# Recurrent head pairs of an RWKV layer: one unrolled block, with the next pair prepared inside the scan and the last pair's group norm inside the inverse

**Trace summary.** How to read it: one execution, slowest core, us unless ns; L and a number is a source line. 1 busy time by engine, 2 the same in 40 slices (tenths; PEclk the granted TensorE clock), 3 DMA queues, 4 the chain that set the end, 5 groups by cost and what they waited for, 6 DMA issues and landing times. The chain is left out here.

```text
span 5069.5 us, 82369 instructions
## 1 busy us (share of the span) xinstructions
PE 4149.7 (82%) x30538; PEld 3342.4 (66%) x30538; DVE 3530.1 (70%) x7070; ACT 1544.5 (30%) x2903; POOL 1767.9 (35%) x1333
## 2 busy tenths in 40 slices
PE   6768667866687559999999938888936899999995
PEld 1336544654477449999999925444935899999994
DVE  3223453355359859999999953334887899999997
ACT  1113222322221653333333321102237333333332
POOL 0011211121124115666666630001330566666665
PEclk8878778877899879999999969999978999999997
DMA  9420000000200279999999931113007999999996
GB/s 352 182 80 2 17 17 15 4 17 2 114 34 1 67 238 402 398 406 403 402 399 406 401 123 50 55 45 125 2 1 199 376 402 400 404 402 400 406 401 229
DMA packets 403142, 1062.48 MB, mean 210 GB/s; under 512 B 37159, under 2 KB 179751, under 8 KB 399656
## 3 DMA queue, kind: packets, MB, share of 16 engines
q1 hardware_dynamic: 250024, 517.18, 27.5%
q0 software_dynamic: 147456, 536.94, 26.9%
q10 hardware_dynamic: 5440, 5.24, 0.3%
HBM read 997.92 MB, written 61.31 MB: 209 GB/s over the span
## 5 line engine op out<-in xcount | busy, mean ns | idle before, releaser
L773 PE MATMUL bank<-h_parts,u_parts 128*128 128x384 f32 x6144 | 1116.9, 336 | 96.3 <-DVE u_parts L848 96.3
L773 PEld LDWEIGHTS bank<-h_parts,u_parts 128*128 128x128 f32 x6144 | 1083.1, 188 | 116.1 <-issue 96.6
L783 PE MATMUL bank<-v_parts,gg_parts 128*128 128x512 f32 x4608 | 1095.7, 391 | 0.0
L745 POOL DMA_INDIRECT u_rows<-in_u_rows,rows_idx x512 | 696.4, 1360 | 1040.4 <-DVE dots L852 665.7
L783 PEld LDWEIGHTS bank<-v_parts,gg_parts 128*128 128x128 f32 x4608 | 861.2, 188 | 170.5
L858 DVE SCALAR_TENSOR_TENSOR rows_y<-v_rows,row_scale,rows_y 128x1024 f32<-128x1024 f32 x512 | 661.0, 1292 | 29.1 <-DMA v_rows<-in_peer_v,rows_idx 13.9
L751 POOL DMA_INDIRECT v_rows<-in_peer_v,rows_idx x512 | 607.3, 1186 | 168.7 <-issue 149.6
L852 DVE CUSTOM_DVE_ANT_0 u_rows<-u_rows,rows_h 128x1024 f32<-128x1024 f32 x512 | 622.3, 1215 | 0.0
L848 DVE TENSOR_TENSOR u_parts<-hT,u_parts 128x1024 fp32r<-128x1024 f32 x260 | 316.6, 1218 | 67.8 <-ACT u_parts L821 44.2
L817 ACT ACTIVATE ge<-bank 128x384 f32<-128x384 f32 x256 | 126.1, 493 | 678.3 <-PE bank L773 609.2
L452 PE MATMUL bank<-hT,wq 128*128 128x128 f32 x2560 | 314.5, 277 | 7.8 <-PEq L60 7.8
(11 more groups left out here) (310 smaller groups left out, 5423.8 us busy)
## 6 DMA issues: line engine op xcount, KB each, us to landing
hT<-in_peer_u SPq DMA_DIRECT2D x260, 512.0 KB
yT<-in_peer_v SPq DMA_DIRECT2D x256, 512.0 KB
w_modt<-in_w_mod SPq DMA_DIRECT2D x24, 2048.0 KB, 15.4
gates<-gates_sb SPq DMA_DIRECT2D x6, 8192.0 KB, 30.5
g_in<-gates SPq DMA_DIRECT2D x256, 192.0 KB
wq<-in_peer_wq SPq DMA_DIRECT2D x32, 512.0 KB, 12.6
w_hy<-in_hy_w_in SPq DMA_DIRECT2D x9, 1536.0 KB, 6.6
w_rkv<-in_w_rkv SPq DMA_DIRECT2D x6, 1536.0 KB, 7.0
```

The source lines that it names most:

```text
L745: pool.indirect_dma_start(ug[n % GR][:, :], None, m.i["u_rows"], bass.IndirectOffsetOnAxis(ap=R.idx[:, n % 2, n // 2:n // 2 + 1], axis=0)) ...
L773: mm = pe.matmul(m.bank[j % 2][:, 0:TD], us[:, j % 2, a, k, :], hs[:, b, k, :], start=(k == 0 and i == 0), stop=(k == KD - 1 and i == 2))
L783: mm = pe.matmul(yb[t][c][:, :], gs[:, j, a, t * P:(t + 1) * P], vs[:, j % 2, b, c * BANK:(c + 1) * BANK], start=(first and i == 0), stop= ...
```

**Old kernel.**

| what | value |
|---|---|
| median of 3 runs | 5071.12 us (5065.1 to 5076.84) |
| profiled execution: its own time, its span | 5071.3 us, 5069.5 us |
| PE, DVE, ACT, POOL busy over the span | 82%, 70%, 30%, 35% |
| mean granted clock of TensorE | 0.902 |
| weights of the next pair loaded (start of each turn in the loop) | 365.6, then each 170.5 us to 1047.6 us |
| last turn, from the load of its state to the return of the tokens | 1218.0 to 1340.5 us |
| step of the last turn's scan, which has no pieces | 3.11 us |

**Reference program.**

```python
def step(s, inp):                                   # one token, one direction
    r_t, w_t, k_t, v_t, kk_t, a_t = inp
    sa = jnp.einsum('bhij,bhj->bhi', s, -kk_t)
    s = (s * w_t[:, :, None, :] + sa[..., None] * (kk_t * a_t)[:, :, None, :]
         + v_t[..., None] * k_t[:, :, None, :])
    return s, jnp.einsum('bhij,bhj->bhi', s, r_t)
...
y = ys[0] + ys[1]                                   # both directions, then a norm per head
y = ((y - mu) * lax.rsqrt(var + GN_EPS)) * gn_g + gn_b
y = (y + sum(r_h * k_bonus * r_k) * v_h) * g
```

**Change tried.** The loop and its boundaries go: six pairs stand in one block, each engine's program runs `build`, `inverse` and `scan` for pair after pair, and semaphores count upwards instead of being cleared. The decay sums, key and receptance products of the next pair stand inside the steps of the scan (VectorE and ScalarE; GpSimd's part moves to them), so receptances (AR) get two buffers and the low-rank products, the gate, the bonus sum and the four turned copies become ten chunks between the tables, in one pair of banks. The group norm of the previous pair stands between units of the inverse, its turning and that of the values at the inverse's end. The inverse keeps its lower blocks by head and turns two 128x128 blocks at once instead of eight of 64x64.

```diff
-        with nc.Fori(0, PAIRS - 1) as f:
-            turn(f, True)
-            clear(nc, s)
-        turn(PAIRS - 1, False)
+    # on each engine, in one block
+    for p in range(PAIRS):
+        build(p)
+        inverse(p)
+        scan(p)
...
+    def chunk(p, c):                                  # TensorE, ten per pair
+        pe.wait_ge(s["rk_ckd"], first_chunk(p) + c)   # the chunk before is evicted
+        if c < GATE:                                  # four turned copies, banks 6 and 7
+            for t in range(TT):
+                mm = pe.transpose(m.bank[6 + t // 4][...], BK[:, c // 2, c % 2, t * P:(t + 1) * P], m.ident[:, :])
...
+        else:                                         # gate, bonus, then low-rank products
+            lora_chunk(p + 1, c - LORA)
+    def build(p):                                     # TensorE
+        pe.wait_ge(s["rk_bk"], p + 1)
...
+        for t in range(TT):
...
+            if 2 * t < chunks(p):
+                chunk(p, 2 * t)
+            if t + 1 < TT:
+                lower(p, t + 1)
+            if t + 2 < TT:
+                tables(p, t + 2)
+            if 2 * t + 1 < chunks(p):
+                chunk(p, 2 * t + 1)
+    def lower(p, t):                                  # lower blocks with the heads on the partitions
...
+                    mm = pe.matmul(m.bank[5][rows(h), CH * q:CH * q + CH], BK[rows(h), d, 0, at:at + CH], AR[p % 2][rows(h), d, t, 0, rows(b)], ...)
...
-    def turned(u, b, q):
-        return pe.matmul(m.bank[u % 2][rows(b), CH * q:CH * q + CH], XT[rows(b), u % TT, q, :], eye[rows(b), :], ...)
+    def turned(p, u, d):
+        return pe.transpose(m.bank[u % 2][:, P * d:P * d + P], XT[:, u % TT, 2 * d:2 * d + 2, :].rearrange("p a b -> p (a b)"), m.ident[:, :])
...
+    # TensorE, inverse, unit 24
+    values_over(p)                                    # five turnings of the values
+    outputs_over(p - 1)                               # five turnings of the last pair's output
...
+    # VectorE, inverse, behind unit n
+    if n == 2: mix(p, VALUE)
+    if n == 6: both_directions(p - 1)
+    if n == 8: means(p - 1)
+    if n == 10: centre(p - 1)
+    if n == 12: squares(p - 1)
+    if n == 14: variances(p - 1)
+    if n == 20: scaled(p - 1)
...
+    # VectorE, scan, step n, between Um and the new state (q is the next pair)
+    if n == 1: decay_forward_before(q)
+    if n == 2: decay_backward_with(q)
+    if n == 5: faded_keys(q, 0)
+    if n == 7 or n == 8: inverse_norm(q, 0 if n == 7 else 3)
+    if n == 9: bonus_product(q)
+    # and behind the new state
+    if n == 0: gated(p - 1); decay_forward(q)
+    if n == 1: decay_backward(q)
+    if n == 2: bonus_values(p)
+    if n == 3: mix(q, KEY)
+    if n == 4: key_direction(q); rated_keys(q)
+    if n == 5: faded_keys(q, 1); bonus_sum(q)
+    if n == 6: mix(q, RECEPTANCE)
+    if n == 7: inverse_norm(q, 1); inverse_norm(q, 2); receptances(q, 0)
+    if n == 8: inverse_norm(q, 4); unit_keys(q); receptances(q, 1)
+    if n == 9: removals(q)
+    def removals(p):                                  # six products of 128x640
+        for d in range(2):
+            ins = dve.tensor_tensor(sa[:, d], sa[:, d], kk[:, :], ALU.mult)
+        for d in range(2):
+            dve.tensor_tensor(AR[p % 2][:, d, :, 0, :], tiles(kk[:, :]), tiles(exc[:, d]), ALU.mult)
+        link(ins)
+        for d in range(2):
+            ins = dve.tensor_tensor(BK[:, d, 0], sa[:, d], cum[:, d], ALU.mult)
+        ins.then_inc(s["rk_bk"], 1)
...
+    # ScalarE, scan, step n, between Zs and Y
+    if n == 1: fades(p + 1, 0)                        # table of exponentials, four activations
+    if n == 2: key_rates(p + 1); early(p + 1, KEY)
+    if n == 3: fades(p + 1, 1)
+    if n == 5: early(p + 1, RECEPTANCE)
+    if n == 6: early(p + 1, NORM)
+    if n == 9: early(p + 1, VALUE)
```

More of the change, by code:

```diff
@@ L1049, in rwkv_pairs, with home @@
[L1049 to L1053, removed]
+        G = buf(ctx, nc, "tables", P, TT, 4, 4, CH)
+        work = buf(ctx, nc, "work", P, 8 * T)
+        def home(shapes):
+            taken, views = 0, []
+            for shape in shapes:
+                n = int(np.prod(shape))
+                names = "abcd"[:len(shape)]
+                views.append(work[:, taken:taken + n].rearrange(f"p ({' '.join(names)}) -> p {' '.join(names)}", **dict(zip(names, shape))))
+                taken += n
+            return views
@@ L1070, in rwkv_pairs @@
+        gT = buf(ctx, nc, "gT", P, 2, T)
+        bonus = buf(ctx, nc, "bonus", P, 2, T)
+        wend = buf(ctx, nc, "wend", P, 2, 2, T // CH)
         xs = m.x[:, :, :].rearrange("p a b -> p (a b)")
         half = TT * D // 2
-        AR = xs[:, 0:half].rearrange("p (d t j n) -> p d t j n", d=2, t=TT, j=2)
+        turns = dict(d=2, t=TT, j=2)
+        AR = [xs[:, 0:half].rearrange("p (d t j n) -> p d t j n", **turns),
+              buf(ctx, nc, "AR", P, half)[:, :].rearrange("p (d t j n) -> p d t j n", **turns)]
@@ L1107, in rwkv_pairs @@
[L1107 to L1161, removed]
@@ L1176, in early_square, with tiles @@
[L1176 to L1183, removed]
+        def tiles(x):
+            return x.rearrange("p (t n) -> p t n", n=P)
@@ new lines, in rwkv_pairs @@
+        STEPS = [(1, 0), (0, 0), (1, 1), (0, 1)] + [(1, c) for c in range(2, 8)]
+        NS = len(STEPS)
+        NCHUNK = [T_CTX // CH, T_LAT // CH]
+        TURNED = UNITS - TT
+        KEY, RECEPTANCE, NORM, VALUE = range(4)
+        BLOCK_OF = {KEY: 1, RECEPTANCE: 0, VALUE: 2}
+        PADDED = {KEY: 0, RECEPTANCE: 0, VALUE: 1}
+        LORA_FIRST, TURN_CHUNKS = 4, 10
+        BKT, GATE, BONUS, LORA = 0, 4, 5, 6
+        PIECES = ([(KEY, 0), (KEY, 1), (KEY, 2)], [(KEY, 3), (KEY, 4), (KEY, 5)], [(KEY, 6), (KEY, 7), None],
+                  [(RECEPTANCE, 0), (RECEPTANCE, 1), (RECEPTANCE, 2)], [(RECEPTANCE, 3), (RECEPTANCE, 4), (RECEPTANCE, 5)], [(RECEPTANCE, 6), (RECEPTANCE, 7), None],
+                  [(NORM, 0), None, (VALUE, 0)], [(VALUE, 1), (VALUE, 2), (VALUE, 3)], [(VALUE, 4), (VALUE, 5), (VALUE, 6)], [(VALUE, 7), None, None])
@@ L1200, in _ @@
                 pool.memset(zp[:, :, :], 0.0).then_inc(s["rk_zero"], 1)
[L1202 to L1213, removed]
-                act.wait_ge(s["rk_early"], 8)
@@ L1270, in _ @@
+                for p in range(PAIRS):
+                    if p >= 1:
+                        pool.wait_ge(s["rk_store"], 32 * p)
+                    pool.memset(st[:, 0], 0.0).then_inc(s["rk_s0"], 1)
                     for n in range(UNITS):
@@ new lines, in inverse @@
+                            if n == 0:
+                                pe.wait_ge(s["rk_ckd"], first_chunk(p) + chunks(p))
+                            if n == 1:
+                                pe.wait_ge(s["rk_xt"], x0 + TT)
+                                pe.wait_ge(s["rk_low"], TT * p + TT)
+                            if n >= 2:
+                                pe.wait_ge(s["rk_t1sb"], u0 + n - 1)
+                            for d in range(2):
+                                for b in range(2):
+                                    for h in range(2):
+                                        mm = first(p, n, b, d, h)
@@ L1351, in _ @@
                             for q in range(4):
                                 for b in range(2):
[L1353 to L1363 removed]
+                                    mm = second(p, u, b, q)
@@ L1364, in _ @@
                             mm.then_inc(s["rk_t2t"], 1)
-                        if 0 <= v < UNITS - TT:
-                            pe.wait_ge(s["rk_xt"], TT + v + 1)
+                        if 0 <= v < TURNED:
+                            pe.wait_ge(s["rk_xt"], x0 + TT + v + 1)
                             if v >= 2:
-                                pe.wait_ge(s["rk_xsb"], v - 1)
-                            for q in range(4):
-                                for b in range(2):
-                                    mm = turned(v, b, q)
+                                pe.wait_ge(s["rk_xsb"], TURNED * p + v - 1)
+                            for d in range(2):
+                                mm = turned(p, v, d)
@@ L1372, in _ @@
                             mm.then_inc(s["rk_xtr"], 1)
-                    pe.wait_ge(s["rk_xt"], TT + UNITS)
-                    pe.wait_ge(s["rk_xsb"], UNITS - TT)
-                    pe.wait_ge(s["rk_state"], 32)
-                    pe.wait_ge(s["rk_s0"], 1)
-                    zu, sb, ob = m.pair[0], m.pair[1], m.pair[2]
-                    def held(n, r):
-                        d = next(d for d in range(2) if place(*STEPS[n], d)[1] == r)
-                        return d, place(*STEPS[n], d)[0]
@@ L1395, in update_y @@
[L1395 to L1403 removed]
+                zu, sb, ob = m.pair[0], m.pair[1], m.pair[2]
@@ new lines, in held, with value_z, value_y @@
+                def held(n, r):
+                    d = next(d for d in range(2) if place(*STEPS[n], d)[1] == r)
+                    return d, place(*STEPS[n], d)[0]
```

(284 more changed lines are left out.)

565 lines of the change are left out of this document (262 added, 303 removed).

**Predicted.** TensorE bounds inverse and scan; preparation and tail, chains of other engines and the loop's boundary, leave that path. Five turns save about 178 us, the last 15, the first preparation 27: about 220 us, giving 4851 us, range 4805 to 4915.

**Effect.** New time over old: 0.9514, so faster.

The changed kernel takes 4822.14 us (median of four runs, 4817.92 to 4827.81) beside 5070.39 us for the kernel before: a ratio of 0.9514, 95% interval [0.9501, 0.9526], 248 us less. The profiled execution's span fell from 5069.5 to 4824.1 us, and the part of the program that was changed from 1033 us (307.1 to 1340.0 us) to 784 us (311.6 to 1096.1 us): all of the gain lies there.

The account below looks back on a forecast made before the run.

Parts of the forecast that it names:

- Some 31 us of VectorE's work go into the scan: Scan: VectorE work from preparation and tail, some 31 us, goes where VectorE was idle, being busy 22.6 of 71.6 us.
- A turn falls from 170.5 to 135 us: Loop over head pairs: one turn falls from 170.5 to about 135 us; five turns save about 178 us.
- tables 25 us: Tables of each pair: with ten chunks put in, they take about 25 us instead of 15.7.
- inverse 42 us: Inverse stage of each turn: about 42 us in the sum, against 36.9 us before.
- products behind the last step 6 us: Behind the scan's last step: six products of 0.82 us stay exposed, about 6 us with latencies.
- The inverse gets about 5 us more: Inverse: group norm, value turning and its eviction add about 5 us.
- The scan loses the low-rank products and takes about 62 us: Scan: without the four low-rank products, at 6.2 us for a step with three pieces, it takes about 62 us.
- The last turn saves about 15 us, the first preparation about 27 us: Ends of the loop: last turn, with nothing to prepare, saves about 15 us; first preparation, without a boundary, about 27 us.
- Slower if inserted work delays the steps and the unrolled program stalls: Scan steps and unrolled program: delays and instruction stalls costing over 45 us a turn end near 5085 us; chance of slower 0.03.

**Why the prediction was right, and where it was not.**

The main cause of the 248 us is the one that the prediction named: work of VectorE and ScalarE that stood between two pairs, with TensorE mostly idle, now runs where TensorE sets the pace. From the last state of a pair to the first table product of the next the kernel before took 47.7 us, the kernel after 4.5 us (means of five gaps). Runs show 119 of the 248 us for two such moves; what remains is told at the end of this section. With the sums, exponentials and products of the preparation moved back behind the scan the kernel took 4899.8 us, 78 us more than 4822.1 us, and the scan did not get shorter (53.9 us from first to last state either way): inside it they cost nothing. With the group norm alone moved back it took 4863.2 us, 41 us more, and the inverse got only 1.2 us shorter. Both undone together with the old inverse cost 136 us, nearly the sum of the three alone (138 us).

The Trainium skill, on its page "Perfetto Trace Analysis", section "Optimization Strategy", says that where the most-contended engine changes over time, performance may be improved by interleaving those regimes. The traces agree: TensorE was busy for 36.0 of the inverse's 36.9 us and for 1.3 of the tail's 18.6 us, and the group norm between the units of the inverse cost 1.2 us there, where behind the scan it takes 10.2 us.

The prediction gave 4851 us. Point by point:

- *Some 31 us of VectorE's work go into the scan.* This was too much by more than double: VectorE's busy time in the scan rose by 13.3 us, from 22.6 to 35.8 us. The sum did not use it.
- *A turn falls from 170.5 to 135 us.* It fell to 126.6 us (364.8 to 997.8 us for five), so five turns gave 219 us and not 178 us. The terms of the sum that were mis-sized: tables 25 us, measured 28.6; inverse 42 us, measured 36.0; scan 62 us, measured 57.9; products behind the last step 6 us, measured 4.4.
- *The inverse gets about 5 us more.* This step failed: it got none. The sum took a unit at its old pace, but first products in four quadrants and turnings of whole 128x128 blocks brought a unit from 1.40 to 1.22 us, which paid for the inserted group norm. With the old form put back the kernel took 4841.4 us, 19 us more.
- *The scan loses the low-rank products and takes about 62 us.* The direction held, the size was too small: the long first steps and their low granted clock (0.66 in the first 18.8 us of the scan before, 1.00 in the first 16.8 us after) went with them. With these products put back into the scan of the kernel that has its preparation behind it, the scan grew by 12.3 us and the tables fell by 8.0 us (means of five turns), 36 us in all. An expectation written before that run held that their place only moves time between stages, and it fell.
- *The last turn saves about 15 us, the first preparation about 27 us.* The last turn's part of this step failed in its account: the kernel before prepares six times, and the sum took that time away seven times, five in the turns, once for the first pair and once more in the last turn. Cut at the first table product of each pair, the stretch ahead of the first pair fell from 86.4 to 53.1 us, more than forecast, and the last pair, from its tables on, rose from 94.0 to 98.2 us: its preparation had gone with the fifth turn already, and its tables, which now carry chunks, take 22.6 instead of 18.5 us. These two gave 29 us together and not 42. That the turns' larger gain covered it, and that the total came within 29 us of the forecast, is in part luck.
- *Slower if inserted work delays the steps and the unrolled program stalls.* Nothing of it showed: in the five turns VectorE waits 0.43 to 1.46 us for TensorE ahead of each state that it writes, no step of the scan looked at takes longer than the 6.2 us of a step with three pieces before, and TensorE is busy for 53.1 of the scan's 57.9 us.

Not settled by a run: where the 111 us come from that remain when preparation, group norm and inverse are undone. Some 33 us of them lie ahead of the first pair's tables (86.4 us before, 53.5 us with the three undone); in the changed kernel part of the first pair's sums and products runs while TensorE computes its projections, and no run took that back. The low-rank products explain some 30 to 36 us if they cost as much there. The rest is read from the trace before alone: the loop's end with its clearing and jump (5.1 us a turn, from the last gated output to the next first instruction), a mix behind the scan (about 5 us with the wait ahead of it), and the serial chain of GpSimd's products and turned copies in the preparation. That engines meet is not among them: with a block for each pair the kernel took 4821.4 us.

**What to carry to other kernels.**

Work of an engine that is idle for more than half of a stage can be put between the steps of that stage; here it cost nothing, and after it the engine still waited ahead of each instruction that the chain needs, which is the thing to look for. Pieces longer than that wait were not tried. The same does not hold for the engine that sets the pace: four small matmuls cost the scan 12.3 us a turn and the tables, where other work stood between them, 8.0 us. When a sum is cut into first, middle and last passes, cut both kernels at the same event, or a stage is counted twice.

**What the runs showed of the hardware.**

A product of VectorE took longer beside GpSimd. In the preparation of the kernel before a product of 128x640 took 2.15 us while GpSimd worked, and 0.82 us, in the same line, when it did not:

```profile
545.58 2.00 POOL L1265 TENSOR_TENSOR bonus<-region 128x640 f32<-128x640 f32 x1
546.10 2.15 DVE L1556 TENSOR_TENSOR sa<-sa,kk 128x640 f32<-128x640 f32 x1
...
554.15 0.82 DVE L1556 TENSOR_TENSOR sa<-sa,kk 128x640 f32<-128x640 f32 x1
```

The Trainium skill, page "SBUF — State Buffer", section "Who interferes with whom", says that a VectorE instruction with two SBUF inputs contends with a GpSimd instruction that reads SBUF. The trace agrees for this product (0.82 to 2.15 us), and in the changed kernel, with GpSimd idle, two of these products took 1.55 us together. Another instruction of VectorE with two SBUF inputs, the running sum of the decays over 128x640, showed no loss: it took 1.48 us beside an operation of GpSimd in the kernel before and 1.48 us with GpSimd idle in the changed one.

Eight 64x64 products that went through all four 64x64 quadrants of TensorE in turn took 0.28 us by starts, eight on two diagonal ones 0.46 us. The products ahead of them, on the diagonal in both kernels, took 0.58 us with the new turnings behind them and 0.46 to 0.47 us with the old, so only the whole unit, 1.22 against 1.40 us, shows what the new form is worth. The granted clock of a scan's first steps was 0.60 to 0.66 with the low-rank products and their evictions among them and 1.00 without.
